# Gate and convolution columns with weights stationary, and five places for cache pages

## The diff under test

For u the roles are swapped: 128 weight columns are stationary, and the high and low columns of x (66 each, side by side, 132) move; the low part of the weights is multiplied with the 66 high columns. The result comes out already turned, as two halves that VectorE adds (`tensor_reduce`) and scales. So the copies and transposes of u are gone. Pages have five homes: the two old places, the place of `key_t` and `score` (two), and one behind `u`; counted from 0, key pieces 2 and 5 go to the one behind `u`, value piece 2 stays in the place of `key_t`, value piece 5 goes to that of `score`, and the points at which value pieces are used are moved. The 16 matmuls with zeros at the start of the kernel are dropped.

```diff
-U_BANK = (3, 0, 1, 3)
+U_PAIR = (2, 0, 2, 0)
...
-WARM = 16
...
-    free += [(V0 + 3, RAW + MORE), (U3 + 3, RAW + MORE + 1)]
+    free += [(V0 + 3, RAW + MORE), (V0 + 2, RAW + MORE + 1)]
...
-THIRD = PIECES + 2
...
+IN_X_RAW_0, IN_X_RAW_1, IN_KEY_T, IN_PROD, IN_SCORE = range(5)
+PAGE_HOME = [IN_X_RAW_0, IN_X_RAW_1, IN_PROD, IN_X_RAW_0, IN_X_RAW_1, IN_PROD, IN_X_RAW_0, IN_X_RAW_1,
+             IN_X_RAW_0, IN_X_RAW_1, IN_KEY_T, IN_X_RAW_0, IN_X_RAW_1, IN_SCORE, IN_X_RAW_0, IN_X_RAW_1]
+THIRD, SCORED = PAGE_HOME.index(IN_KEY_T), PAGE_HOME.index(IN_SCORE)
...
 def page_free(i):
 
-    return max([j + 1 for j in range(i) if page_of(j)[0] == page_of(i)[0]], default=0)
+    return max([j + 1 for j in range(i) if PAGE_HOME[j] == PAGE_HOME[i]], default=0)
...
+            [("beside_u", [P, 16, NU], F32), ("page_k", [P, GRP * D_ATTN], F32)],
...
+                if i == IN_SPARE_1:
+                    sp.wait_ge(page_used, SCORED + 1)
...
-                if i >= RING and i != THIRD:
+                if page_free(i):
                     pool.wait_ge(page_used, page_free(i))
+                if i == SCORED:
+                    pool.wait_ge(w_used, U3 + 3)
...
             load_piece(1)
+            load_piece(2)
...
-                if kt == 0:
-                    pe.wait_ge(kv_taken, (4, 5, 6, 8)[turn])
-                cols = slice(BLK * part, BLK * (part + 1))
-                out, hi, lo = acc[0:NU, U_BANK[turn], :], w_hi[:, i % HI, cols], lo_at(i, cols)
-                mm(out, a[:, kt, 0, 0:NU], hi, start=kt == 0, stop=False)
-                mm(out, a[:, kt, 1, 0:NU], hi, start=False, stop=False)
-                return mm(out, a[:, kt, 0, 0:NU], lo, start=False, stop=kt == KT - 1)
+                pair = U_PAIR[turn]
+                for m in range(4):
+                    if kt == 0 and turn == 3:
+                        pe.wait_ge(u_taken, 3 + m // 2)
+                    elif kt == 0:
+                        pe.wait_ge(kv_taken, (3, 5, 7)[turn] + m // 2)
+                    cols = slice(BLK * part + P * m, BLK * part + P * (m + 1))
+                    bank, first = acc[:, pair + m // 2], 2 * NU * (m % 2)
+                    mm(bank[:, first:first + 2 * NU].rearrange("p (s t) -> p s t", s=2), w_hi[:, i % HI, cols],
+                       a[:, kt, :, 0:NU], start=kt == 0 and m % 2 == 0, stop=False)
+                    end = mm(bank[:, first:first + NU], lo_at(i, cols), a[:, kt, 0, 0:NU], start=False,
+                             stop=kt == KT - 1 and m % 2 == 1)
+                return end
...
-            pe.wait_ge(blank_ok, 1)
-            pe.wait_ge(x_in[0], 16)
-            blank = w_hi[:, HI - 1, :]
-            for n in range(WARM):
-                width = (132, BLK)[n % 2]
-                last = mm(acc[:, 3, 0:width], blank[:, 0:P], blank[:, BLK:BLK + width], start=True, stop=True)
-            last.then_inc(blank_used, 1)
...
+                if g == 0:
+                    turn_keys(0)
                 project_in(i, 0)
                 project_in(i, 1)
-                if g == 0:
-                    turn_narrow(2)
-                turn_keys(2 * g)
                 if g:
+                    turn_keys(2 * g)
                     score_keys(2 * g - 1)
...
-                    if i == U3 + 2 and part == 3:
+                    if i == U3 + 3 and part == 3:
                         weigh_piece(2)
...
-                    if i == V0 and part == 1:
-                        turn_narrow(5)
-                        weigh_piece(3)
                     if i == V0 and part == 3:
                         score_prompt(0)
-                    if i == V0 and part == 3:
+                        weigh_piece(3)
+                    if i == V0 + 1 and part == 1:
                         weigh_piece(4)
...
-                    if i == V0 + 2 and part == 1:
                         weigh_piece(5)
-                    if i == V0 + 3 and part == 1:
+                    if i == V0 + 3 and part == 0:
                         weigh_piece(6)
...
             def take_narrow(b):
...
+                turn = b - Q_B
+                first = 4 * U_ORDER[turn]
+                dve.wait_ge(w_used, end_of("u", U_ORDER[turn]))
+                for half in range(2):
+                    v.tensor_reduce(u[:, first + 2 * half:first + 2 * half + 2, :],
+                                    acc[:, U_PAIR[turn] + half, 0:4 * NU].rearrange("p (m s t) -> p m t s", m=2, s=2),
+                                    AX, ALU.add).then_inc(u_taken, 1)
+                dve.wait_ge(u_taken, 2 * (turn + 1))
+                v.tensor_tensor(u[:, first:first + 4, :], u[:, first:first + 4, :],
+                                rstd[:, 0:NU].unsqueeze(1).to_broadcast([P, 4, NU]), ALU.mult).then_inc(qu_ok, 1)
```

More of the change, by code:

```diff
@@ L119 @@
 IN_X2_N = HOME.index(RAW + MORE + SPARE)
+IN_SPARE_1 = HOME.index(RAW + MORE + 1)
 assert IN_X2_N < ATT + 4
@@ L126, with page_turn @@
 GRP = 2
-THIRD = PIECES + 2
[L130 to L134, removed]
+IN_X_RAW_0, IN_X_RAW_1, IN_KEY_T, IN_PROD, IN_SCORE = range(5)
+PAGE_HOME = [IN_X_RAW_0, IN_X_RAW_1, IN_PROD, IN_X_RAW_0, IN_X_RAW_1, IN_PROD, IN_X_RAW_0, IN_X_RAW_1,
+             IN_X_RAW_0, IN_X_RAW_1, IN_KEY_T, IN_X_RAW_0, IN_X_RAW_1, IN_SCORE, IN_X_RAW_0, IN_X_RAW_1]
+THIRD, SCORED = PAGE_HOME.index(IN_KEY_T), PAGE_HOME.index(IN_SCORE)
+def page_turn(i):
+    return sum(PAGE_HOME[j] == PAGE_HOME[i] for j in range(i + 1))
 def page_free(i):
-    return max([j + 1 for j in range(i) if page_of(j)[0] == page_of(i)[0]], default=0)
+    return max([j + 1 for j in range(i) if PAGE_HOME[j] == PAGE_HOME[i]], default=0)
 SUB = PAGE // GRP
@@ L201, in build_step @@
             [("key_t", [P, 2, N_H, P], F32), ("score", [P, PAST + DEC], F32)])
-        (x_sq, x_sq_next), (u, u_tanh, prod, k_kept), (x2_op, h_op, up_c, relu, sq_relu, x2_g), (v_t, v_nat) = aliased(
+        (x_sq, x_sq_next), (u, u_tanh, prod, k_kept), (_, page_k), (x2_op, h_op, up_c, relu, sq_relu, x2_g), (v_t, v_nat) = aliased(
             [("x_sq", [P, KC, T], F32), ("x_sq_next", [P, KC, T], F32)],
@@ L255, in build_step @@
         raw_in = [sem(f"raw_in{r}") for r in range(RAW + MORE + SPARE + ONCE)]
-        page_in = [sem(f"page_in{r}") for r in range(RING + 1)]
+        page_in = [sem(f"page_in{r}") for r in range(5)]
         last_in = [sem(f"last_in{nb}") for nb in range(4)]
@@ L261, in build_step @@
         x_sq_a, x_sq_v, warmed = sem("x_sq_a"), sem("x_sq_v"), sem("warmed")
-        blank_ok, blank_used = sem("blank_ok"), sem("blank_used")
         rstd_ok = sem("rstd_ok")
@@ L266, in build_step @@
         lam_v, lam_mm, lam_a = sem("lam_v"), sem("lam_mm"), sem("lam_a")
-        z_copied, z_turned, qu_ok = sem("z_copied"), sem("z_turned"), sem("qu_ok")
+        z_copied, z_turned, u_taken, qu_ok = sem("z_copied"), sem("z_turned"), sem("u_taken"), sem("qu_ok")
         q_sq_ok, q_sum, q_root, q_v, q_ok = sem("q_sq_ok"), sem("q_sum"), sem("q_root"), sem("q_v"), sem("q_ok")
@@ L327, in page_at @@
         def page_at(i):
-            return page_x[:, :] if i == THIRD else page[:, page_of(i)[0], :]
+            if PAGE_HOME[i] < RING:
+                return page[:, PAGE_HOME[i], :]
+            return {IN_KEY_T: page_x, IN_PROD: page_k, IN_SCORE: spare_1}[PAGE_HOME[i]][:, :]
         block = ctx.enter_context(nc.Block())
@@ L385, in load_piece @@
                                         in_offset=bass.IndirectOffsetOnAxis(ap=rows[:, g:g + 1], axis=0))\
-                    .then_inc(page_in[page_of(i)[0]], 16)
+                    .then_inc(page_in[PAGE_HOME[i]], 16)
             pool.memset(warm[:, :], 1.0).then_inc(warmed, 1)
-            pool.memset(w_hi[:, HI - 1, 0:2 * BLK].bitcast(F32), 0.0).then_inc(blank_ok, 1)
             pool.dma_start(pages[:, :], pages_in).then_inc(pages_ok, 16)
@@ L404, in _ @@
                 .then_inc(state_ok, 1)
-            for i in range(RING, PIECES + RING):
+            for i in range(RING + 1, PIECES + RING):
                 load_piece(i)
@@ L420, in _ @@
             pool.wait_ge(kv_taken, 12)
-            pool.wait_ge(z_turned, Q_B + U_B)
+            pool.wait_ge(z_turned, Q_B)
             pool.tensor_copy(v_kept[:, 0:4], v_t[:, :, 0:NU]).then_inc(v_kept_ok, 1)
@@ L464, in turn_narrow @@
                     pe.wait_ge(qu_ok, b)
[L465 to L472, removed]
                 for m in range(4):
                     cols = slice(P * m, P * (m + 1))
[L475 to L479, removed]
+                    last = mm(aux[:, 3, NO * m:NO * (m + 1)], z_row[0:2 * NO, b, cols], c["eyes"][0:2 * NO],
+                              start=True, stop=True)
                 last.then_inc(z_turned, 1)
@@ L489, in wide @@
                     if kt == 0 and kind == "k" and b == 1:
-                        pe.wait_ge(*((z_copied, 3) if m == 3 else (kv_taken, m + 1)))
+                        pe.wait_ge(*((kv_taken, m + 1) if m < 2 else (u_taken, m - 1)))
                     if kt == 0 and kind == "v" and b == 0:
```

(33 more changed lines are left out.)

## What the kernel has to compute

```python
def project_in(x, l, attn_norm, w_in, q_norm, k_norm):
    z = rms_norm(x, attn_norm[l]) @ w_in[l]        # 2048 -> q 1024 | k 1024 | v 1024 | u 2048
    ...
    return rms_norm(q, q_norm[l]), rms_norm(k, k_norm[l]), v, u

def diff_attn_core(q, k, v, q_pos, k_pos, lam):
    ...
    p = jax.nn.softmax(s, axis=-1)
    a = p[:, :, 0] - lam * p[:, :, 1]
    return jnp.einsum('bhqk,bkhe->bqhe', a, v.astype(jnp.float32))

def conformer_conv(u, prev, dw_w, dw_b, ln_g, ln_b):
    a, g = jnp.split(u, 2, axis=-1)
    h = a * jax.nn.sigmoid(g)
    ext = jnp.concatenate([prev.astype(h.dtype), h], axis=1)
    # depthwise convolution of 31 taps, layer norm, silu
    ...

def finish_layer(x, o_attn, c_out, l, attn_subln, w_out, mlp_norm, w_up, w_down):
    ...
    x = x + jnp.concatenate([oa, c_out], axis=-1) @ w_out[l]
    h = rms_norm(x, mlp_norm[l]) @ w_up[l]          # 2048 -> 8192
    return x + jnp.square(jax.nn.relu(h)) @ w_down[l]
```

## Where the time went without the edit

| | us |
|---|---|
| time before, median of 3 runs | 675.52 (673.99 to 676.5) |
| profiled execution, its own time | 668.04 |
| span of its slowest core | 666.5 |
| PE busy | 537.8 (81%) |
| VectorE busy | 508.1 (76%) |
| ScalarE busy | 425.7 (64%) |
| DMA, HBM read | 213 MB, 321 GB/s over the span |

### One profiled run, no edit

How to read it: one execution, slowest core, us unless ns; L and a number is a source line. 1 busy time by engine, 2 the same in 40 slices (tenths; PEclk the granted TensorE clock), 3 DMA queues, 4 the chain that set the end, 5 groups by cost and what they waited for, 6 DMA issues and landing times.

```text
span 666.5 us, 8954 instructions; the slowest of 8 cores (658.2 to 666.5 us)
## 1 busy us (share of the span) xinstructions
PE 537.8 (81%) x3100; PEld 364.1 (55%) x3100; DVE 508.1 (76%) x409; ACT 425.7 (64%) x362; POOL 27.9 (4%) x33
## 2 busy tenths in 40 slices
PE   3998999989998999896889888766767666766676
PEld 2876698656576985454554554433434433433443
DVE  2789554557979558998798998777777777787778
ACT  5777732568432368787777777666666666666665
POOL 1001110111210000000000000000000000000000
PEclk9899999999999999999999999999999999999999
DMA  8999998889999999999999999999999999999992
GB/s 242 333 345 336 343 323 276 259 259 325 332 339 338 302 316 328 341 342 341 344 339 337 337 346 340 340 336 341 345 339 335 343 338 342 337 344 338 336 336 82
DMA packets 33821, 214.83 MB, mean 322 GB/s; under 512 B 3516, under 2 KB 3772, under 8 KB 9292
## 3 DMA queue, kind: packets, MB, share of 16 engines
q1 hardware_dynamic: 31056, 195.80, 87.3%
q0 software_dynamic: 2720, 18.44, 8.7%
HBM read 213.00 MB, written 1.23 MB: 321 GB/s over the span
## 4 chain that ended last, share of the span: by engine, by line
DMA 36%; PE 34%; SPq 10%; DVE 9%; issue 6%; ACT 5%; DVEq 0%; POOL 0%; ACTq 0%; POOLq 0%
DMA raw<-w_all 12%; DMA more<-w_all 10%; SPq L352 10%; DMA spare<-w_all 5%; DVE w_lo L1242 5%; DMA page<-cache_v,rows 4%; ACT w_hi L981 4%; DMA page<-cache_k,rows 4%; PE acc L497 4%; PE aux L896 3%; PE acc L499 3%; PE acc L498 3%; PE aux L897 3%; DVE more_lo L1242 2%; PE acc L919 2%
## 5 line engine op out<-in xcount | busy, mean ns | idle before, releaser
L1242 DVE TENSOR_TENSOR w_lo<-raw,w_hi 128x2048 fp32r<-128x2048 f32 x120 | 273.7, 2289 | 66.2 <-ACT w_hi L981 65.8
L981 ACT CAST w_hi<-raw 128x2048 fp32r<-128x2048 f32 x120 | 227.9, 1904 | 100.1 <-DMA raw<-w_all 53.9
L896 PE MATMUL aux<-w_hi,x_op 128*72 128x512 f32 x256 | 102.6, 401 | 36.2 <-DVE w_lo L1242 18.3
L919 PE MATMUL acc<-w_hi,h_op 128*100 128x512 f32 x248 | 71.4, 410 | 55.2 <-DVE w_lo L1242 24.9
L1242 DVE TENSOR_TENSOR more_lo<-more,w_hi 128x2048 fp32r<-128x2048 f32 x40 | 91.6, 2290 | 23.2 <-ACT w_hi L981 23.1
L981 ACT CAST w_hi<-more 128x2048 fp32r<-128x2048 f32 x40 | 76.2, 1904 | 36.7 <-DMA more<-w_all 24.7
L919 PEld LDWEIGHTS acc<-w_hi,h_op 128*100 128x100 f32 x248 | 36.6, 166 | 89.5 <-issue 80.6
L497 PE MATMUL acc<-a,w_hi 128*128 128x276 f32 x256 | 77.9, 304 | 8.5 <-DVE w_lo L1242 8.5
L896 PEld LDWEIGHTS aux<-w_hi,x_op 128*72 128x72 f32 x256 | 36.1, 141 | 75.2 <-issue 57.6
L498 PE MATMUL acc<-a,w_hi 128*128 128x276 f32 x256 | 75.2, 294 | 0.0
L499 PE MATMUL acc<-a,w_lo 128*128 128x276 f32 x240 | 70.7, 295 | 0.0
(11 more groups left out here) (237 smaller groups left out, 674.0 us busy)
## 6 DMA issues: line engine op xcount, KB each, us to landing
raw<-w_all SPq DMA_DIRECT2D x121, 1024.0 KB, 20.4
more<-w_all SPq DMA_DIRECT2D x40, 1024.0 KB, 31.8
spare<-w_all SPq DMA_DIRECT2D x21, 1024.0 KB, 31.0
x_raw<-x_t SPq DMA_DIRECT2D x4, 552.0 KB, 17.4
once<-w_all SPq DMA_DIRECT2D x1, 1024.0 KB, 12.2
raw<-w_all SPq DMA_DIRECT2D x4, 256.0 KB, 26.1
cst<-constants POOLq DMA_DIRECT2D x1, 420.0 KB, 17.1
ext_out<-ext POOLq DMA_DIRECT2D x1, 384.0 KB, 13.9
```

What stands on the lines that cost most here:

```text
L896: mm(aux[0:2 * NO, b % 2, :], op, w_hi[:, i % HI, cols], start=kt == 0, stop=False)
L919: last = mm(acc[0:LO0 + NO, nb, :], op, w[:, BLK * nb:BLK * (nb + 1)], start=b + j == 0 and first, stop=False)
L981: copy(w_hi[:, i % HI, :], raw_at(i)).then_inc(hi_ok, 1)
L1242: v.tensor_tensor(lo_at(i), raw_at(i), w_hi[:, i % HI, :].bitcast(F32), ALU.subtract).then_inc(lo_ok, 1)
```

## Expected

DMA bounds the kernel, and PE holds it up before 151 us, losing 11.6 us. Cheaper gate parts, a shorter key-page wait and earlier fetching, 3 + 3 + 3 = 9 us, gave 666.5 us, range 660 to 676.

## Measured

Change in run time: +6.0%.

The changed kernel took 719.69 us (median of 4 runs, 713.91 to 727.21) against 674.75 us of the kernel before in the same rounds. The ratio is 1.060, with a 95% interval of 1.056 to 1.065: 6% slower. Ratios here leave out executions in which the cores of one die ran at a lower clock and took longer, two of these four, while the medians hold all of them. The profiled execution took 714.77 us, its span is 713.2 us.

The account below looks back on a forecast made before the run.

Parts of the forecast that it names:

- The price of a short matmul: Gate and convolution parts, 119 to 151 us: 0.06 to 0.07 us each, 0.19 us less a part, 3 us over 16 parts.
- The rival in the prediction: Gate and convolution parts: short matmuls cost 0.11 us each, 48 parts after 119 us cost 9 us, 684 us; slower 0.10.
- What bounds the kernel: Before 151 us PE holds up DMA, losing 11.6 us against 340 GB/s; past attention DMA runs full.
- a shorter wait: Attention stage: a third place for key pages removes most of PE's first, 4.5 us wait, some 3 us.
- a megabyte fetched early: Attention stage: the third key-page place lets about 1 MB more be fetched early, another 3 us at 340 GB/s.
- The dropped zeros: Kernel start: the warming matmuls lie in the wait for x; their loss was given nothing.

## Review

### Why the prediction was wrong: the clock fell under short matmuls, and each was priced too low

The prediction was 666.5 us, 9 us faster; measured were 719.7 us against 674.8, 6% slower.

**The main cause is TensorE's clock.** With weights stationary, PE ran u (the gate and convolution columns) as matmuls of 132 and 66 moved columns, each behind a load of 128 columns. In the first gate stage the granted clock fell from 1.0 to 0.5, that is from 2.4 to 1.2 GHz, while PE was running little else but these, a few transposes and a few small sums, and it rose again once the keys' matmuls of 276 columns ran; it fell once more in the last two gate stages. From 66 to 101 us and from 170 to 231 us it stood at 0.5, with PE busy for 95.3 of these 96 us. A part of u (128 x 512 weights) took 1.71 us there instead of 0.89. Some 165 of the 256 pairs of matmuls of u ran at the lower level, 0.21 us longer each: about 35 us of PE time. With every matmul of u moving 256 columns instead, the number of matmuls and loads unchanged, the clock stood at 0.95 and 0.94 there, and the kernel came from 1.060 to 1.024 of the kernel before: 3.7 of the 6.0%, about 25 us. That is rather less than the clock costs, as a part still takes 0.06 us more there than 132 and 66 columns do at full clock, and PE waits 7.3 instead of 0.7 us for VectorE to take u. With 132 columns in each, one core of an execution ran the first gate stage at 0.51 and another of the same die at 1.00; the first ended 14.0 us later. This is the first step of the prediction that failed: it had no term for the clock at all. It took it for granted that PE keeps the 1.00 that the trace of before shows in this stretch, where u moved 512 columns at a time.

The Trainium skill's page "TensorE: Matmul & The Clock Gate" says in Part 1 that "the default state is throttled, and activity releases the throttle", with 1.2 and 2.4 GHz as its two levels. The trace agrees on the levels (0.50 and 1.00). It also shows an engine that the records call busy for 35.0 of 35 us at the lower one.

**The price of a short matmul was mis-sized.** This is the second step that failed. The prediction gave each 0.06 to 0.07 us, and a part of u about 0.5 instead of 0.69 us. At full clock it was 0.11 on average (0.22 a pair), 0.89 us a part: 0.20 us more than before instead of 0.19 less. What went wrong is the choice of the row: it took transposes of 66 rows by 128 columns, 0.06 us each, as the price of a full 128-column load. The transposes of 128 by 128 in the same trace, 8 in 0.88 us, gave 0.11, and that was right. The number of rows isn't the reason: eight plain matmuls with loads of 72 rows by 128 columns and 36 moved columns took 0.90 us in the changed kernel before its clock fell, 0.11 each. The rival in the prediction, that every short matmul costs what a 128-column transpose does, had this price, and 684 us; it too missed the clock, at whose lower level the price is 0.21 us. The columns don't set that price: a pair of 132 and 132 columns took 0.22 us, like one of 132 and 66. At 256 columns a matmul took 0.12 us. That the weight load sets the price is inferred from this; no run changed the size of the load alone.

The Trainium skill's page "TensorE: Matmul & The Clock Gate" puts, in its section "LDWEIGHTS (loading the stationary operand)", a load at its column count over 1.2 GHz, 107 ns for 128 columns, and so would have had a part at 8 x 0.107 = 0.85 us, an estimate from that page. The trace agrees at full clock with 0.11 us; at half clock a matmul with the same load took 0.21 us, twice that figure, and there the measurement decides: the time follows the granted clock.

**The remainder of the loss, 2.4%, is put down to u at full clock**, as the version with 256 columns has it. Eight matmuls of 0.12 us are 0.95 us a part against 0.69, and over 64 parts that makes 17 us more PE work, 0.26 x 64. In addition PE waited 7.3 us for VectorE to take u from the accumulators; before, ScalarE copied them out. These two add up to 24 us, and the output projection began at 261.4 us there, against 236.2 in the kernel with the page plan alone, 25.2 us later. In the span 18 of them are seen (682.1 against 663.9 us); no run takes the two causes apart.

**What bounds the kernel was right, for a loss.** The prediction said that PE in the attention stage holds DMA up, and that the end moves with it. In the changed kernel the start of the output projection moved by 44.6 us and the span by 46.7, with 340 GB/s from 300 to 600 us in both. The same argument ran against the forecast: a slower PE there went through to the end in full. A gain did not: with the page plan alone the output projection began 8.7 us earlier than before (in profiles from two chips), and the kernel gained only 2.7 us. A likely reason is that little is to be won where DMA is nearly full already: from 178 to 245 us it moved 334 instead of 327 GB/s.

**The page plan helped, as predicted, but by less.** PE's 10 us of waits for pages went down to 0.4 us. With the page plan alone the kernel took 0.996 of the time before (0.9945 to 0.9975), 2.7 us, where the prediction had 3 us for a shorter wait and 3 us for a megabyte fetched early. One part of the expected gain did show: DMA moved 319 instead of 287 GB/s from 82 to 119 us. From 119 to 151 us it stayed at 280 against 278, as PE was then busy for 32.0 of 32 us; there the freed wait was filled with work, and DMA still waited for PE: in the queue that fetches the weight chunks, the waits for PE between 82 and 151 us add up to 67 us.

**The dropped zeros cost nothing that shows**, as the prediction had it: the matmuls of u begin at 63.5 us against 63.2, and the clock is 1.00 from 20 to 60 us. No run put them back by themselves.

How much of the 25 us belongs to each of the two holes isn't separated for the changed kernel; 14 us for the first is measured in the version with 132 columns only. By count, 54 of the 165 slow pairs lie in the first hole and the others in the second.

### What to carry to other kernels

Before making a wide operand stationary and a narrow one moving, count matmuls times the price of a full weight load, and take that price from a row with the same stationary size and type; below it fewer moved columns gained nothing here (0.22 us for a pair of 132 and 66 as for one of 132 and 132). Then look at the granted clock row: in a stretch where PE sets the pace it can fall under short matmuls, as here, although PE is busy all the time, and then moving columns that nobody needs can be faster than moving only the useful ones.

### What the runs showed of the hardware

- More work was faster: matmuls of 256 columns, of which 132 (or 66) are needed, ran at 0.12 us with the clock at 0.95, where 132 and 66 columns ran at 0.27 and 0.16 us with the clock at 0.50.
- At half the clock a matmul behind a load of 128 columns took 0.21 instead of 0.11 us.
- Two cores of one die ran the same program in the same execution with the first gate stage at 0.51 and 1.00 of the clock, 684.4 and 670.4 us.
